# Expert sums in two DRAM tensors, and gate and up projections streamed together through full blocks of a mixture-of-experts kernel

**Profile.** One profiled execution on the slowest core, in us unless ns is written; L12 is line 12 of the kernel. 1 busy time (PEld: TensorE's weight loads), 2 busy tenths in 40 slices (PEclk: granted clock), 3 DMA queues, 4 the chain that ended last, 5 costly groups with the idle time before them and its releaser, 6 DMA issues.

```text
span 2693.3 us, 32216 instructions
## 1 busy us (share of the span) xinstructions
PE 2417.6 (90%) x11763; PEld 1511.8 (56%) x11763; DVE 820.4 (30%) x1456; ACT 338.4 (13%) x527; POOL 489.0 (18%) x655
## 2 busy tenths in 40 slices
PE   6999999999989999889999778468999999999895
PEld 3444444444456666666667533125566666666684
DVE  3426271623261111111111169945411111111112
ACT  3010100100101111111111120022011111111111
POOL 0101010100002232222233200000022323332221
PEclk8999999999989999999999978678999999999997
DMA  9424343331118999999999530111499999999984
GB/s 347 160 90 141 109 141 109 119 131 76 63 56 325 347 341 348 352 352 330 350 347 328 205 125 0 63 43 71 165 353 352 353 341 346 353 371 333 343 304 158
DMA packets 164602, 622.14 MB, mean 231 GB/s; under 512 B 31142, under 2 KB 39438, under 8 KB 128842
## 3 DMA queue, kind: packets, MB, share of 16 engines
q1 hardware_dynamic: 112762, 510.09, 49.1%
q0 software_dynamic: 51792, 111.42, 15.3%
HBM read 617.08 MB, written 65.33 MB: 253 GB/s over the span
## 4 chain that ended last, share of the span: by engine, by line
DMA 40%; PE 38%; DVE 10%; issue 6%; ACT 2%; POOLq 1%; DVEq 0%; POOL 0%; ACTq 0%
DMA sum_rows<-arena 37%; PE ps L1121 6%; PE ps L978 5%; PE ps L988 4%; PE ps L1021 4%; DVE arena L1672 4%; PE ps L1008 3%; PE ps L1141 3%; PE ps L1227 2%; DMA arena<-u_rows,arena 2%; PE ps L1050 2%; PE ps L1001 2%; PE ps L948 1%; DMA h<-in_mod_w 1%; PE ps L1114 1%
## 5 line engine op out<-in xcount | busy, mean ns | idle before, releaser
L1121 PEld LDWEIGHTS ps<-arena,ring 128*128 128x128 f32 x4800 | 592.7, 205 | 58.3 <-issue 53.8
L1121 PE MATMUL ps<-arena,ring 128*128 128x128 f32 x4800 | 616.9, 291 | 2.7 <-issue 2.7
L684 POOL DMA_INDIRECT sum_rows<-arena x134 | 216.0, 1612 | 875.8 <-DMA sum_rows<-arena 578.6
L1141 PE MATMUL ps<-ring,arena 128*128 128x512 f32 x600 | 268.6, 592 | 0.0
L1114 PE MATMUL ps<-cst,arena 128*128 128x128 f32 (+1 forms) x1088 | 163.6, 289 | 86.8 <-DMA arena<-u_rows,arena 84.5
L1630 DVE COPY arena<-ps 128x512 f32<-128x512 f32 x59 | 40.8, 692 | 608.5 <-PE ps L1114 608.5
L666 POOL COPY arena<-arena 128x1 int32 (+1 forms) x274 | 128.7, 470 | 508.7 <-issue 455.8
L1129 PE MATMUL ps<-ring,arena 128*64 128x256 f32 x1888 | 216.8, 382 | 0.0
L1114 PEld LDWEIGHTS ps<-cst,arena 128*128 128x128 f32 (+1 forms) x1088 | 135.7, 195 | 127.7 <-DMA arena<-u_rows,arena 90.4
L823 ACT ACTIVATE arena<-ps,arena 128x1024 f32<-128x1024 f32 (+1 forms) x134 | 124.1, 926 | 501.3 <-PE ps L1141 336.1
L673 POOL DMA_INDIRECT arena<-u_rows,arena x140 | 149.1, 1065 | 128.6 <-POOL arena L666 108.6
(11 more groups left out here) (271 smaller groups left out, 1958.7 us busy)
## 6 DMA issues: line engine op xcount, KB each, us to landing
ring<-in_moe_w SPq DMA_DIRECT2D x402, 1024.0 KB, 11.9
h<-in_mod_w POOLq DMA_DIRECT2D x80, 512.0 KB, 5.1
ring<-in_ret_w_in SPq DMA_DIRECT2D x8, 2048.0 KB, 11.6
ring<-in_conv_w SPq DMA_DIRECT2D x6, 2048.0 KB, 12.9
ring<-in_mod_w SPq DMA_DIRECT2D x4, 2048.0 KB, 20.9
ring<-in_ret_w_in SPq DMA_DIRECT2D x8, 1024.0 KB, 11.0
ring<-in_ret_w_out SPq DMA_DIRECT2D x4, 2048.0 KB, 7.9
ring<-in_shared_w SPq DMA_DIRECT2D x6, 1024.0 KB, 7.3
```

The source lines that it names most:

```text
L684: pool.indirect_dma_start(dst, bass.IndirectOffsetOnAxis(ap=idx_col[:, 2 + s:3 + s], axis=0), yb[:, s, 0:W] if halves else yb[:, s, :], No ...
L1121: last = pe.matmul(ps[:, bank, f * P:(f + 1) * P], w[:, t, f * P:(f + 1) * P], xT[:, s, t, :], start=(t == 0), stop=(t == KT - 1))
L1141: last = pe.matmul(ps[:, (5, 2)[s] + half, :], ex_hT[:, s, f, :], w2[:, f, half * W:(half + 1) * W], start=(f == 0), stop=(f == FT - 1))
```

**Starting point.**

| | us |
|---|---|
| kernel before, median of 3 runs | 2699.44 |
| its runs | 2694.87 to 2705.2 |
| the profiled execution, own time | 2695.43 |
| the profiled execution, span | 2693.3 |
| TensorE (PE) busy | 2417.6 (90%) |
| VectorE (DVE) busy | 820.4 (30%) |
| GpSimd (POOL) busy | 489.0 (18%) |
| ScalarE (ACT) busy | 338.4 (13%) |
| DMA engines, queues q1 and q0 | 49.1% and 15.3% of the span |

**Computes.**

```python
D_MODEL, SEQ, CTX_LEN, DEPTH = 1024, 512, 256, 2
N_EXPERTS, TOP_K, EXPERT_DIM, SHARED_DIM, MOE_BLOCK = 64, 8, 256, 256, 128

def swiglu(t, w1, w3, w2):
    return (jax.nn.silu(t @ w1) * (t @ w3)) @ w2

def moe_ffn(hh, w_router, router_bias, w1, w3, w2, ws1, ws3, ws2):
    ...
    # eidx, wsel: the 8 experts of each token and their weights, by sigmoid scores within 4 of 8 groups
    ...
    def block(acc, inp):
        toks, ws, e = inp                     # up to 128 tokens of one expert
        y = swiglu(hf[toks], w1[e], w3[e], w2[e])
        return acc.at[toks].add((y * ws[:, None]).astype(acc.dtype)), None

    routed, _ = lax.scan(block, jnp.zeros_like(hf), (row_tok..., row_w..., blk_e))
    out = routed + swiglu(hf, ws1, ws3, ws2)
    return out.reshape(shp)

def reference(...):                           # layer 0: retention, layer 1: Conformer convolution
    for i in range(DEPTH):
        ...
        u = modulate(rms_norm(h, norms[i, 0]), sh_m, sc_m)
        y = retention_mixer(u, uc, ...) if kind == 0 else conv_module(u, ...)
        h = h + g_m * rms_norm(y, norms[i, 1])
        u = modulate(rms_norm(h, norms[i, 2]), sh_f, sc_f)
        h = h + g_f * rms_norm(moe_ffn(u, *moe_args), norms[i, 3])
    return h
```

**Change tried.** Slot 1's outputs are added into a tensor of their own, sum_odd, one for each layer, and slot 0's into sum_rows as before. An add, and ScalarE's scaling into the buffer that it reads, now wait for the add of the same slot one pair earlier. The two tensors of both layers are filled with zeros from SBUF in layer 0 before the expert loops; at a layer's end both sets of sums are read, and VectorE (parts 0 and 1) and GpSimd (parts 2 and 3) join them.

In a full block TensorE now holds the turned tokens, 128 x 128 at a time, and 256 gate and 256 up columns stream by in one pass of 512, eight passes a block; half of them stand before the turn of the next tokens and half behind it. The hidden values then have tokens on partitions, so two transposes (turn_h) and a copy by VectorE (copy_hT) turn them ahead of the second product. The gate has no signal of its own any more: silu and the next load of w1 wait for the whole block's gate and up. Several semaphores of the convolution and the normalization are merged, with the same waits.

```diff
@@ -179,6 +179,7 @@
         u_rows = [nc.dram_tensor(f"u_rows{i}", [SEQ, D], F32, kind="Internal").ap() for i in range(2)]
 
         sum_rows = nc.dram_tensor("sum_rows", [SEQ + 1, D], F32, kind="Internal").ap()
+        sum_odd = [nc.dram_tensor(f"sum_odd{i}", [SEQ + 1, D], F32, kind="Internal").ap() for i in range(2)]
 
 
...
@@ -273,6 +274,8 @@
         yb = view(4096, 2048).rearrange("p (s d) -> p s d", s=2)
         macc = view(6144, 4096).rearrange("p (j d) -> p j d", j=NT)
         mubuf = view(10240, 2048).rearrange("p (s d) -> p s d", s=2)
+        odd_acc = ring[3].rearrange("p (j d) -> p j d", j=NT)
+        zeros = odd_acc[:, 0, :]
         hsT = view(12288, 1024).rearrange("p (f n) -> p f n", f=FT)
         sgs = view(13312, 1024).rearrange("p (f n) -> p f n", f=FT)
...
@@ -526,7 +527,11 @@
                 sp.dma_start(bias, moe_bias[i].partition_broadcast(P)).then_inc(mf.bias, 16)
                 if i == 0:
                     sp.wait_ge(mf.zero, 1)
-                    sp.dma_start(sum_rows[SEQ].rearrange("(r z) -> r z", z=P), zero[0:D // P, :]).then_inc(mf.zeroed, 16)
+                    for spare in (sum_rows, sum_odd[0], sum_odd[1]):
+                        sp.dma_start(spare[SEQ:SEQ + 1, :], zeros[0:1, :]).then_inc(mf.zeroed, 16)
+                    for layer in range(2):
+                        for j in range(NT):
+                            sp.dma_start(sum_odd[layer][j * P:(j + 1) * P, :], zeros).then_inc(mf.zeroed, 16)
                 sp.wait_ge(mf.ctrl, i + 1)
                 pairs = sp.value_load(ctrl[0:1, BLOCKS:BLOCKS + 1], min_val=1, max_val=PAIRS)
 
@@ -564,9 +569,8 @@
                 load(1, 2, e, m.w2)
                 with sp.Fori(1, pairs) as it:
                     e = [block_expert(it * 2 + s) for s in range(2)]
-                    sp.wait_ge(m.g1, it * 2 - 1)
+                    sp.wait_ge(m.up, it * 2 - 1)
                     load(0, 0, e[0], m.w1)
-                    sp.wait_ge(m.up, it * 2 - 1)
                     load(0, 1, e[0], m.w3)
                     sp.wait_ge(m.up, it * 2)
                     load(1, 0, e[1], m.w1)
...
@@ -577,6 +581,7 @@
                 sp.wait_ge(mf.tail, i + 1)
                 for j in range(NT):
                     sp.dma_start(macc[:, j, :], sum_rows[j * P:(j + 1) * P, :]).then_inc(mf.sums[j], 16)
+                    sp.dma_start(odd_acc[:, j, :], sum_odd[i][j * P:(j + 1) * P, :]).then_inc(mf.sums[j], 16)
 
...
@@ -652,7 +657,7 @@
                 m = mo[i]
                 pool.wait_ge(s_h, h_base[mixer] + 2 * NT)
                 if i == 0:
-                    pool.memset(zero, 0.0).then_inc(mf.zero, 1)
+                    pool.memset(zeros, 0.0).then_inc(mf.zero, 1)
...
@@ -674,16 +679,18 @@
                                             bounds_check=SEQ - 1, oob_is_err=False)\
                         .then_inc(m.xg[s], 16)
 
-                def add(s, b, n, halves):
-
+                def add(s, it, n, halves):
+
+                    b = it * 2 + s
+                    after(pool, m.yo[s], it * 16)
                     column(2 + s, half_idx if halves else sum_idx, b, n)
-                    after(pool, m.yo, b * 16)
                     pool.wait_ge(m.yc, b + 1)
                     pool.sem_inc(s_pool, 1)
-                    dst = sum_rows.rearrange("r (h d) -> (r h) d", h=2) if halves else sum_rows
+                    into = sum_odd[i] if s else sum_rows
+                    dst = into.rearrange("r (h d) -> (r h) d", h=2) if halves else into
                     pool.indirect_dma_start(dst, bass.IndirectOffsetOnAxis(ap=idx_col[:, 2 + s:3 + s], axis=0),
                                             yb[:, s, 0:W] if halves else yb[:, s, :], None,
-                                            bounds_check=2 * SEQ if halves else SEQ, oob_is_err=False, compute_op=ALU.add).then_inc(m.yo, 16)
+                                            bounds_check=2 * SEQ if halves else SEQ, oob_is_err=False, compute_op=ALU.add).then_inc(m.yo[s], 16)
 
                 def pair(it, halves):
 
@@ -691,13 +698,13 @@
                     gather(1, it * 2 + 3, it * 4 + 4)
                     pool.wait_ge(m.xt, it * 2 + 3)
                     gather(0, it * 2 + 4, it * 4 + 5)
-                    add(0, it * 2, it * 4 + 6, False)
-                    add(1, it * 2 + 1, it * 4 + 7, halves)
+                    add(0, it, it * 4 + 6, False)
+                    add(1, it, it * 4 + 7, halves)
 
                 gather(0, 0, 1)
                 gather(1, 1, 2)
                 pool.wait_ge(mf.init, (i + 1) * 16 * NT)
-                pool.wait_ge(mf.zeroed, 16)
+                pool.wait_ge(mf.zeroed, 16 * (3 + 2 * NT))
                 pool.wait_ge(m.xt, 1)
                 gather(0, 2, 3)
                 pool.wait_ge(mf.tok, i * 2 + 2)
@@ -707,9 +714,13 @@
                     pair(it, False)
                 pool.wait_ge(m.xg[0], pairs * 16 + 32)
                 pool.wait_ge(m.xg[1], pairs * 16 + 16)
-                pool.wait_ge(m.yo, pairs * 32)
+                for s in range(2):
+                    pool.wait_ge(m.yo[s], pairs * 16)
                 pool.wait_ge(m.xc, pairs * 2 + 1)
                 pool.sem_inc(mf.tail, 1)
+                for j in range(2, NT):
+                    pool.wait_ge(mf.sums[j], i * 32 + 32)
+                    pool.tensor_tensor(macc[:, j, :], macc[:, j, :], odd_acc[:, j, :], ALU.add).then_inc(mf.joined_pool, 1)
 
             moe(0, "ret")
             moe(1, "conv")
...
@@ -808,7 +819,7 @@
 
                 def silu(s, it):
 
-                    act.wait_ge(m.g1, it * 2 + (s + 1))
+                    act.wait_ge(m.up, it * 2 + (s + 1))
                     act.activation(ex_g[:, s, :], ps[:, 4 * s, 0:F], ACT.Silu).then_inc(m.sg, 1)
...
@@ -816,10 +827,10 @@
                     act.wait_ge(m.up, it * 2 + 2)
                     act.activation(half_g, ps[:, 4, 0:P], ACT.Silu).then_inc(m.sg, 1)
 
-                def scale_y(s, it, src, dst, table, added):
+                def scale_y(s, it, src, dst, table):
 
                     act.wait_ge(m.y, it * 2 + (s + 1))
-                    after(act, m.yo, added)
+                    after(act, m.yo[s], it * 16)
                     act.activation(dst, src, ACT.Copy, scale=weight(table, it * 2 + s)).then_inc(m.yc, 1)
 
...
@@ -831,15 +842,15 @@
                 for it in mixed_pairs(act, split):
                     silu(0, it)
                     silu_half(it)
-                    scale_y(0, it, *y_out(0), wslot, it * 32 - 16)
-                    scale_y(1, it, ps[:, 7, :], yb[:, 1, 0:W], half_wslot, it * 32)
+                    scale_y(0, it, *y_out(0), wslot)
+                    scale_y(1, it, ps[:, 7, :], yb[:, 1, 0:W], half_wslot)
                 for it in full_pairs(act, split, pairs):
                     silu(0, it)
                     silu(1, it)
-                    scale_y(0, it, *y_out(0), wslot, it * 32)
-                    scale_y(1, it, *y_out(1), wslot, it * 32)
+                    scale_y(0, it, *y_out(0), wslot)
+                    scale_y(1, it, *y_out(1), wslot)
                 between(FAST, f"moe{i}", n_mix[1] if i == 0 else None, lambda j: macc[:, j, :],
-                        lambda j: act.wait_ge(mf.sums[j], i * 16 + 16), mjunk, cjunk)
+                        lambda j: act.wait_ge(mf.joined_pool if j >= 2 else mf.joined_dve, i * 2 + j % 2 + 1), mjunk, cjunk)
 
...
@@ -1114,13 +1125,20 @@
                         last = pe.transpose(dst, xg[0:r, s, :].rearrange("n (p t) -> n t p", t=KT)[:, t, :], ident[0:r, 0:r])
                     last.then_inc(m.xt, 1)
 
-                def up(s, bank, w):
-
+                def up(s, steps):
+
+                    w = ring_all[:, s * 6144:s * 6144 + 4096].rearrange("p (w t n) -> p t w n", w=2, t=KT)
+                    for t in steps:
+                        last = pe.matmul(ps[:, 4 * s, :].rearrange("p (w n) -> p w n", w=2), xT[:, s, t, :], w[:, t],
+                                         start=(t == 0), stop=(t == KT - 1))
+                    return last
+
+                def turn_h(s, n):
+
+                    pe.wait_ge(m.hm, n)
                     for f in range(FT):
-                        for t in range(KT):
-                            last = pe.matmul(ps[:, bank, f * P:(f + 1) * P], w[:, t, f * P:(f + 1) * P],
-                                             xT[:, s, t, :], start=(t == 0), stop=(t == KT - 1))
-                    return last
+                        last = pe.transpose(ps[:, (1, 7)[s], f * P:(f + 1) * P], ex_g[:, s, f * P:(f + 1) * P], ident)
+                    last.then_inc(m.ht, 1)
 
                 def up_half():
 
@@ -1128,13 +1146,12 @@
                         for f in range(FT):
                             last = pe.matmul(ps[SMALL * f:SMALL * (f + 1), 4, 0:F].rearrange("p (w m) -> p w m", w=2), xTh[:, t, :], expert_up(1, t, f),
                                              start=(t == 0), stop=(t == KT - 1), tile_position=(0, SMALL * f))
```

(82 more changed lines are left out.)

**Outcome.** New time over old: 1.0024, so close to no change.

| | us |
|---|---|
| kernel before, median of 10 runs | 2698.07 (2692.92 to 2705.2) |
| kernel after, median of 10 runs | 2704.78 (2698.47 to 2707.94) |
| ratio after to before | 1.0024, 95% interval 1.0013 to 1.0035 |
| profiled execution after, span | 2705.7 |

The change made the kernel 0.24% slower, within half a per cent, where 49 us less was forecast.

What follows compares the result with a forecast made beforehand. Three close limits bound the expert loops: the chain of adds, DMA engines 96.5% busy, then TensorE. Loops gain 67 us, ends and zero stores cost 18, so 49 us faster: 2650 us, range 2605 to 2692.

Steps and rivals of the forecast that it cites:

- The chain of adds: Expert loops: adds into sum_rows wait for one another, delaying gathers, TensorE waiting 1.5 us a pair; two tensors end this.
- The gain of 1.0 us a pair: Expert loops: DMA engines allow 0.7 us, more if waiting stretched packets; 1.0 us taken over 59 mixed, 8 full pairs, 67 us.
- TensorE's own saving: Full blocks' gate and up products: 8.2 us a block held, 7.2 us streamed; two more turns cost 0.3 us, their waits 0.3.
- The ends: Layer ends: reading and adding second sums costs 8 us a layer, 16 us; zero stores during routing about 2 us.
- The other side named: Expert loops: slot 0's gate weights released about 4 us later, a pair loses 0.2 us, 2730 us; chance of slower 0.07.

**Why the prediction was wrong.**

**The main cause.** The forecast was 49 us faster; it came out 0.24% slower (2698.07 to 2704.78 us). The expert loops stood at two limits of nearly the same height, the chain of scatter-adds into one tensor and the loading of the expert weights by DMA engines that are 96% busy, and the change took away only the first. TensorE's 84.5 us of waiting for gathered tokens became 98.2 us of waiting for expert weights, the two loops took 1452.8 us before and 1452.8 us after in the profiled executions (by the medians they gained about 10 us), and reading and joining a second set of sums cost about 16 us at the two layer ends. What shows it is taking bytes away: with half of the load of each block's third matrix, w2, left out in the loops, the change was worth 85.9 us (2646.64 against 2560.76 us), and TensorE then worked 346.66 of 350 us. In layer 0, whose blocks are the same in all runs, the change brought its loop from 695.3 to 643.5 us with fewer bytes, and from 716.5 to 709.6 us with all of them. Fewer bytes also let a load land sooner (9.6 us in the median for the gate and up weights, 1 MB each, against 11.3, from 1050 to 1400 us), so these runs do not tell the engines' rate from the two slots that let no load start earlier; nor do they divide the 85.9 us between the two tensors and the streaming.

**The chain of adds, right in the main.** The prediction said that adds waiting on one another hold back the gathers and that two tensors end this. Both hold: the turns wait 2.2 us for anything after it, and with fewer bytes, but one tensor, the adds still took 9.2 us each and gathers were still waited for, 57.4 us. But the tie was loose: with the products streamed and the one tensor kept, GpSimd waited 555.4 us for adds as before (578.6) and TensorE only 9.8 us for gathers, and 98.2 us for weights instead.

**The gain of 1.0 us a pair, wrong; this is the step that failed.** The prediction read 19.9 us of DMA work in a pair of 20.6 us, allowed 0.7 us, and took 1.0, as if waiting had stretched the packets. Packets all but kept their speed: the engines are 96.5% busy before and 95.6% after, moving 347 and 351 GB/s from 1050 to 1400 us, 2% more in a busy us. (The 20.6 us are 350 us over 17; by the w2 loads the pairs stood 21.2 us apart, and the idle part is 0.7 us of them too.) The 0.7 us would still have given 47 - 18 = 29 us faster, so the step failed in treating idle DMA time as time to be had. With two weight slots it was not: a load waits for a product to free its slot and the product waits for the load. After one stall of 4 us the engines were 0.59 busy while SyncE waited for a product, and TensorE had a granted clock of 0.50, 1.2 GHz (eight records of 512 columns took 6.02 us instead of 3.6), so a stall costs again. The loops' gain is about 10 us in place of 67, 0.15 us a pair: the kernel lost 6.5 us, and the reads and joins cost 16.4. By the ratios some 5 us of it come with the two tensors and 5 with the streaming, each near the edge of its interval; layer 1's loop scatters by 8 us between single traces (743.2 us with the join, 732.0 and an estimated 3 for other routing without it), so the split stays open.

**TensorE's own saving, sized wrong.** The prediction put the held-weight products at 8.2 us a block, their share of all busy time, and the streamed ones at 7.2. The first figure had stretches at a lower clock in it: after a stall for tokens 32 records took 5.40 us in the kernel before, in place of 3.7. Where TensorE was never held up, a full block's 64 records of 128 columns took 7.31 us and its 16 streamed ones of 512 columns 7.03 us. The Trainium skill, "TensorE: Matmul & The Clock Gate", section "Wait — 56ns, not 53.3ns?", has 55.6 ns for 128 columns back to back and 215.7 ns for 512 at the full clock; an estimate from it, two array passes for each of the records here, is 7.1 and 6.9 us a block, and the trace agrees in the difference of 0.2 to 0.3 us. Two more turns and their wait eat that up: an unhindered mixed pair went from 18.66 to 18.56 us between its w2 loads, a full pair from 22.95 to 23.61 us, which over 59 and 8 pairs is 6 us less and 5 us more.

These are the issues of w2 loads from which the full pair is read, in the kernel before (start, us to the second):

```profile
2613.38 3.82 SPq L540 DMA_DIRECT2D ring<-in_moe_w  x2
...
2636.33 3.82 SPq L540 DMA_DIRECT2D ring<-in_moe_w  x2
```

and in the kernel after:

```profile
1469.90 4.82 SPq L545 DMA_DIRECT2D ring<-in_moe_w  x2
...
1493.51 4.82 SPq L545 DMA_DIRECT2D ring<-in_moe_w  x2
```

**The ends, right.** The prediction took 8 us a layer for reading and joining the second sums and 2 for the zero stores. Without reading and joining, the part between and behind the loops took 419.2 us in place of 435.6, 8.3 us less between the layers and 8.1 at the end; the kernel took 2684.33 us, 18 us less than the change by the ratios, of which an estimated 3 us come from one full pair that other routing made a mixed one. The zero stores, eight of 512 KB, were not tried alone; they went out during routing, nothing waits for them in the trace, and the part ahead of the loops took 817.2 us with them and 816.7 us without them, in the kernel with the streaming alone.

**The other side named, not the cause.** The prediction's way to a slower kernel was the later release of slot 0's gate weights. That was a rival for the weight waits, and it falls: with the gate streamed and released first the kernel took 2712.43 us and waited 100.4 us at slot 1's product; with the old products and two tensors it took 2706.58 us and waited 104.9 us. The release decides who waits, and with all bytes in the waits stay near 100 us. Streaming alone, with the late release, was even a little faster than the kernel before, ratio 0.998 (0.9963 to 0.9996), and the two tensors alone slower, 1.0042 (1.0026 to 1.0058).

**What to carry to other kernels.**

When an engine's waits and a DMA share of 96% stand in the same stretch, first ask what the waiting becomes once its cause is gone: price the gain by the DMA time left idle (here 0.7 us a pair at best), and less than that where loads and products release each other in turn (here 0.15). The share alone does not name the limit: it was still 0.95 where TensorE hardly waited. Take the cost of a product from a stretch without stalls, not from the total busy time, which holds passes at the lower clock. To tell two limits of equal height apart, take bytes out of both kernels: alone 52 us came back, with the change 144 us. Where the altered outputs steer later work, as routing does here, compare the part ahead of that: layer 0's loop gave 21.2 and 66.1 us.

**What the runs showed of the hardware.**

The DMA engines can be fully busy at very different rates. In the kernel after, a 4 us stretch with 0.12 of 1.71 MB from gathers and adds had a share of 1.02 and 428 GB/s; one with 0.44 of 1.23 MB from them had 1.05 and 308 GB/s. Their part of the bytes is not the whole of it: in the kernel before, the stretch from 1100 to 1104 us had 421 GB/s with 0.59 of 1.68 MB from them, and what sets the rate stays open. From 1050 to 1400 us the gathers and adds were 15% of the bytes (18.33 of 122.77 MB) and 22% of the engines' time (20.8 of 95.6). The Trainium skill, "DMA: Bandwidth & Descriptors", section "Where 436 GB/s comes from", puts the ceiling of the ports at 435.2 GB/s; the 428 GB/s here agree with it. The same section has transfers between HBM and SBUF held to about 358 GB/s by the HBM side; the 4 us stretches at 410 to 428 GB/s do not agree with that, though the mean from 1050 to 1400 us, 347 and 351 GB/s, lies below it.

An indirect add of a block's rows took 9.6 us from issue to landing in the full kernel and 9.2 us with a sixth of the weight bytes out and the DMA engines 91% busy. At the end of layer 0 of the kernel before, with no loads on the way and the engines at most 31% busy in any 5 us stretch, the last two took far less:

```profile
1530.09 5.99 DMA sum_rows<-arena
...
1536.97 2.89 DMA sum_rows<-arena
```

They moved 0.27 MB together, about half of what the adds of a pair do in the loops (an estimate, half of 17.66 MB over 17 pairs), so these rows do not tell what fewer bytes and what the missing loads gave; that the weight traffic stretches an add, and with it the chain, is likely but not shown.
